# A two-block transformer kernel: some work around the first gathered expert rows is put in another order

### Which function is being tuned?

```python
def peer_ffn(h, w_query, sub_keys, expert_u, expert_v):
    def block_fn(hb):                                  # 128 tokens
        q = (hb @ w_query).reshape(t, PEER_HEADS, 2, PEER_HALF)
        s = jnp.einsum('thpc,hpnc->thpn', q, sub_keys)
        v1, i1 = lax.top_k(s[:, :, 0], PEER_TOPK)      # 16 of 128
        v2, i2 = lax.top_k(s[:, :, 1], PEER_TOPK)
        cand = (v1[..., :, None] + v2[..., None, :]).reshape(...)
        cand_idx = (i1[..., :, None] * PEER_NKEYS + i2[..., None, :]).reshape(...)
        best, pos = lax.top_k(cand, PEER_TOPK)         # 16 of 256
        experts = jnp.take_along_axis(cand_idx, pos, axis=-1)
        gate = jax.nn.softmax(best, axis=-1)
        u, vsel = expert_u[experts], expert_v[experts]
        act = jax.nn.gelu(jnp.einsum('thkd,td->thk', u, hb), approximate=False)
        return jnp.einsum('thk,thkd->td', gate * act, vsel)
# before it, in the block:
#   x = x + mod[:, 2] * (concat([ret_lat, diff_lat]) @ w_out)
#   h2 = rms_norm(x, norm2_g) * (1 + mod[:, 4]) + mod[:, 3]
#   x = x + mod[:, 5] * peer_ffn(h2, ...)
```

### Which lines change?

The choice of unit 1's experts leaves the pieces between the dot products and is run whole after unit 0's choice, ahead of unit 0's gates. Tile 1's sums (TensorE) and root (ScalarE) come after the first eight slots and no longer before them, and tile 1's norm on VectorE after the first part of unit 2's choice. Two parts of the retention output of tile 1 (`outputs(2, (1,))`, `outputs(3, (1,))`) move ahead on TensorE, to either side of tile 0's transposition; with them go the squares on ScalarE and `norm_ret(1, 3)` on VectorE, and `turn_mixed(1)` is done before the last modulation product. GpSimd no longer waits for `mix_ready` at its third gather. The two exponentials of the gates follow each other more closely on ScalarE. No computation is added or left out.

```diff
@@ -828,8 +828,6 @@
                     n = unit * TOPK + i
-                    if n == 2:
-                        pool.wait_ge(mix_ready, NT)
                     if n == GS:
@@ -1039,9 +1037,9 @@
             features_out(0)
-            tile_root(0)
             ret_squares(1)
             head_roots(4, 12, 16)
+            tile_root(0)
             features_out(1)
@@ -1087,8 +1085,9 @@
             scores_out(1)
+            gate_exp(0)
             tokens_turned_out(0)
-            gate_exp(0)
+            gate_exp(1)
             n_step = 1 + PAIR
@@ -1109,11 +1108,8 @@
                 weights(0, 0, i)
-                if i == 0:
-                    gate_exp(1)
                 queries_out(2 + i)
                 scores_out(2 + i)
-            tile_root(1)
@@ -1141,6 +1137,8 @@
                                 (tile_squares, tile_rsqrt)[half](0)
+                    if n_half == 0:
+                        tile_root(1)
                     if n_half == 10:
@@ -1626,6 +1624,7 @@
             norm_diff(1, 2)
+            norm_ret(1, 3)
@@ -1702,7 +1701,6 @@
-                norm_ret(1, 3)
                 v.reciprocal(std_tok, bank[6][:, T + P:T + P + 1])
@@ -1822,6 +1820,8 @@
                 dve.wait_ge(top_expd, unit + 1)
+                if unit == 0:
+                    dve.wait_ge(top_exp, 2)
                 settle()
@@ -1861,8 +1861,6 @@
-                yield from best_keys(1)
-                yield from choose(1)
                 yield from decode(1, 0, TOPK)
@@ -1876,6 +1874,8 @@
             finish_all(decode(0, 8, 8))
+            finish_all(best_keys(1))
+            finish_all(choose(1))
             gates_of(0)
@@ -1889,7 +1889,7 @@
                 if unit == 0:
-                    early = itertools.chain(second_unit(), second_tile(), normed(1), best_keys(ahead), choose(ahead))
+                    early = itertools.chain(second_unit(), second_tile(), best_keys(ahead), normed(1), choose(ahead))
                 elif ahead < UNITS:
@@ -1907,7 +1907,7 @@
                         if unit == 0 and i < TOPK - 2:
-                            advance(early, 4)
+                            advance(early, 2 if i < 8 else 3 if i < 10 else 5)
                         elif i < 9:
@@ -2488,6 +2488,7 @@
             mod_products(pe, 4, (1, 2))
+            outputs(2, (1,))
@@ -2531,6 +2532,7 @@
             turn_mixed(0)
+            outputs(3, (1,)).then_inc(ret_y, 1)
             for n in range(N_OUT):
@@ -2606,13 +2608,11 @@
             key_scores(0)
-            outputs(2, (1,))
-            outputs(3, (1,)).then_inc(ret_y, 1)
             pe.wait_ge(x2_ready, N_OUT)
+            turn_mixed(1)
             pe.wait_ge(x_here, 112)
...
             query(1)
-            turn_mixed(1)
             pe.wait_ge(mod_out, 12)
@@ -2632,7 +2632,6 @@
                 key_scores(2 + i)
-            sums_over_features(pe, sq2[1], N_OUT + 1)
@@ -2645,6 +2644,8 @@
                             query(Q_AT[n_half], (j - 4,))
+                    if n_half == 0:
+                        sums_over_features(pe, sq2[1], N_OUT + 1)
                     if n_half == 9:
...
                         clear(3)
```

### Where does the old version spend its time?

One profiled execution on the slowest core, in us unless ns is written; L12 is line 12 of the kernel. 1 busy time (PEld: TensorE's weight loads), 2 busy tenths in 40 slices (PEclk: granted clock), 3 DMA queues, 4 the chain that ended last, 5 costly groups with the idle time before them and its releaser, 6 DMA issues.

```text
span 1361.1 us, 16375 instructions
## 1 busy us (share of the span) xinstructions
PE 1164.9 (86%) x5988; PEld 714.4 (52%) x5988; DVE 715.2 (53%) x1862; ACT 395.7 (29%) x1096; POOL 289.5 (21%) x275
## 2 busy tenths in 40 slices
PE   6999999988999987778777777778999998777796
PEld 4887878864655632223222323325878875333342
DVE  2365532579667777766767766553752515311112
ACT  2203532243333233333223333222531423000011
POOL 0000000214444444434443444440030000000000
PEclk8999998999999999999999999999999998988999
DMA  9711228589999999999999999997421474999996
GB/s 392 300 68 62 94 101 369 210 372 379 412 421 421 422 421 422 421 422 412 421 422 421 418 422 398 420 418 320 181 94 63 186 294 192 427 425 423 425 385 255
DMA packets 60283, 446.79 MB, mean 328 GB/s; under 512 B 6704, under 2 KB 7088, under 8 KB 10160
## 3 DMA queue, kind: packets, MB, share of 16 engines
q0 software_dynamic: 36864, 268.45, 47.8%
q1 hardware_dynamic: 22912, 175.97, 31.9%
q10 hardware_dynamic: 432, 1.40, 0.3%
HBM read 444.74 MB, written 1.05 MB: 328 GB/s over the span
## 4 chain that ended last, share of the span: by engine, by line
PE 55%; DMA 32%; DVE 6%; ACT 4%; issue 2%; SPq 0%; DVEq 0%; ACTq 0%
DMA arena<-uv_in,arena 25%; PE bank L2600 12%; PE bank L2441 9%; PE bank L2953 4%; PE bank L2707 4%; DMA wring<-moe_in 4%; DVE arena L1904 3%; PE bank L2561 3%; PE bank L2508 2%; PE bank L2912 2%; PE bank L2969 2%; PE bank L2704 2%; PE bank L2939 2%; DMA arena<-moe_in 1%; PE bank L649 1%
## 5 line engine op out<-in xcount | busy, mean ns | idle before, releaser
L2600 PE MATMUL bank<-arena 128*128 128x512 f32 x1024 | 476.0, 608 | 116.8 <-ACT arena L1107 116.8
L823 POOL DMA_INDIRECT arena<-uv_in,arena x256 | 275.0, 1074 | 641.7 <-PE bank L2600 370.3
L1904 DVE CUSTOM_DVE_ANT_0 arena<-arena 128x1024 f32<-128x1024 f32 x256 | 313.5, 1224 | 185.8 <-DMA arena<-uv_in,arena 184.9
L2600 PEld LDWEIGHTS bank<-arena 128*128 128x128 f32 x1024 | 187.4, 192 | 375.6 <-ACT arena L1107 191.8
L1099 ACT ACTIVATE arena<-arena 128x2 f32<-128x2 f32 x128 | 26.2, 205 | 415.5 <-DVE arena L1904 415.3
L2441 PE MATMUL bank<-wring,arena 128*128 128x256 f32 x608 | 134.0, 381 | 1.0 <-DVE arena L1425 1.0
L2441 PEld LDWEIGHTS bank<-wring,arena 128*128 128x128 f32 x608 | 115.1, 191 | 17.9 <-DVE arena L1425 1.1
L1107 ACT ACTIVATE arena<-const,arena 128x128 f32<-128x128 f32 x256 | 86.7, 386 | 0.0
L2953 PE MATMUL bank<-arena 128*32 128x512 f32 x288 | 62.7, 644 | 7.8 <-DMA arena<-moe_in 4.9
L2953 PE MATMUL bank<-wring,arena 128*32 128x512 f32 x288 | 62.7, 636 | 7.0 <-DMA wring<-moe_in 7.0
L1103 ACT ACTIVATE arena<-arena 128x1 f32<-128x1 f32 x256 | 61.4, 287 | 4.2
(11 more groups left out here) (482 smaller groups left out, 1363.5 us busy)
## 6 DMA issues: line engine op xcount, KB each, us to landing
wring<-stream_in SPq DMA_DIRECT2D x63, 1024.0 KB, 9.4
wring<-moe_in SPq DMA_DIRECT2D x14, 2048.0 KB, 17.3
arena<-moe_in SPq DMA_DIRECT2D x26, 1024.0 KB, 17.6
arena<-moe_in SPq DMA_DIRECT2D x12, 2048.0 KB, 18.9
wring<-moe_in SPq DMA_DIRECT2D x13, 1024.0 KB, 14.0
arena<-stream_in SPq DMA_DIRECT2D x4, 1024.0 KB, 19.7
arena<-uv_in,arena POOLq DMA_INDIRECT x256, 12.8
arena<-moe_in SPq DMA_DIRECT2D x4, 512.0 KB, 10.6
```

The lines of the kernel that those rows point to most:

```text
L823: pool.indirect_dma_start(G[:, j, :], None, uv_d, src).then_inc(gathered[j], 16)
L1904: v.tensor_tensor_reduce(out=junk, in0=G[:, j, 0:D], in1=h2[:, t, :], scale=1.0, scalar=0.0, op0=ALU.mult, op1=ALU.add, accum_out=dots[:, ...
L2600: ins = mm(bank[1 + 2 * tile + c][:, :], diag[:, j, :], G[:, j, D + c * 512:D + (c + 1) * 512], start=False, stop=False, skip_group_check= ...
```

### How fast was the old version?

| | before |
|---|---|
| median of 3 runs | 1363.77 us (1362.94 to 1364.66) |
| the profiled execution | 1362.94 us, its span 1361.1 us |
| PE, DVE, ACT, POOL busy, share of the span | 86%, 53%, 29%, 21% |
| DMA rate, 340 to 600 us of the span | 420 GB/s, DMA engines' share 1.01 |
| DMA rate, 249 to 260 us | 1 GB/s, share 0.01 |
| first and second gather issued | 259.50 and 260.93 us |
| ninth gather (n = 8) issued | 287.40 us |
| VectorE idle before unit 0's gates (L1826), ended by ScalarE | 5.97 us, until 274.71 us |
| largest entry of the chain that ended last | DMA, gathers, 25% of the span |

### What happened to the run time?

New time over old: 0.9957, so close to no change.

| | before | after |
|---|---|---|
| median, 6 runs each | 1363.93 us (1362.07 to 1365.92) | 1357.76 us (1356.62 to 1362.15) |
| ratio, 95% interval | | 0.9957 [0.9941, 0.9973] |
| the profiled execution, its span | 1362.94 us, 1361.1 us | 1362.15 us, 1360.3 us |
| start of the fourth modulation product (L649) to the first gather | 218.93 to 259.50, 40.57 us | 226.21 to 264.02, 37.81 us |
| first to last gather issued | 259.50 to 916.1, 656.6 us | 264.02 to 916.6, 652.6 us |

The account below looks back on a forecast made before the run. DMA transfers, saturated at about 420 GB/s, were taken as the bound from the first gathers. 1363.8 - 4.8 + 0.7, with 0.3 us of the second dip, gave about 1359.5; plus 0.3, 1359.8 us (8 in 10: 1356.5 to 1363.2).

Parts of the forecast that it names:

- the second dip: After the main DMA gap, a dip to a share of 0.88 adds 0.6 us of idle; 0.3 us of it was credited.
- The first gather later by 0.7 us: Ahead of the first gather: 1.95 us of moved TensorE work, mostly taken up by two waits, charged as 0.7 us.
- The gap goes, worth 4.8 us and 0.3 us of a second dip, less 0.3 us: After the first eight gathers: 4.8 us of DMA idling goes, with 0.3 us of a dip; 0.3 us charged for VectorE waiting.
- The wait of VectorE for tile 1's root: Before tile 1's norm: the root comes later, so VectorE may stand with dots waiting; 0.3 us added.
- Sums and root moved, and the early choice: At slots 4 to 7: both moves free these slots from about 297 us on, before the queue runs dry, saving 4.8 us.
- the way to the other side: Second-round gathers: root waits behind eight slots, gap only moves by ten microseconds, giving 1365.5 us; slower overall had 7%.
- Saved gap time reaches the end: Behind the gap: all of a saved DMA gap should reach the end, as the share stays near 1.00.

### Why was the prediction right or wrong?

The prediction was 1359.8 us with a range of 1356.5 to 1363.2 us, 4 us less than before. Measured were 1357.76 us, 6.2 us less, and 5.3 us less in a second set of runs. The direction and the range held; one term of the sum had the wrong sign, and the credit was given to the wrong parts of the change. That the number came within about 2 us is partly luck: the start was charged 0.7 us and gave 2.8 us, while the gap was credited 4.8 us and the time from first to last gather fell by 2.0 to 4.0 us, so that the two errors offset each other in part. (The sum for the gap, the start and the second dip is 1359.4 us; it was written as about 1359.5 us.)

**The main cause.** The gain has two halves. The first gather comes 2.8 us sooner (37.8 us after the fourth modulation product instead of 40.6), because two retention parts now fill short idle stretches of TensorE and its clock no longer falls to half during tile 0's output projection: 7.41 us instead of 10.26 us. And the gap in the transfers, 5.8 us of idle DMA between 270 and 360 us, shrinks to 1.45 us in one trace of the changed kernel and 2.6 us in another, because tile 1's sums and root no longer stand before slots 4 to 7, and because the slots come free early enough for that to help. From first to last gather 652.6 and 654.6 us passed in these traces instead of 656.6 us. 2.8 us and 2.0 to 4.0 us make 4.8 to 6.8 us, against 5.3 and 6.2 us in the medians.

**The first gather later by 0.7 us: this is the step that failed.** The prediction took 1.95 us of TensorE work as moved onto the path of the first gather, and let two waits of 0.72 and 0.74 us take up most of it. That arithmetic is sound at full clock; with the two parts computed early, the projection started 8.10 us after the fourth modulation product instead of 8.00 us, so they cost 0.1 us. But the row on which it rested showed 10.26 us for matmuls that take 7.41 us at full clock, and the granted clock in the windows behind those waits was 0.50. With the same two parts computed twice, so that nothing came sooner and TensorE only had 1.95 us more to do, the first gather came at 37.82 us all the same. The median fell by 3.0 us, with an interval of the ratio that just holds no change ([0.9965, 1.0009]), so it is the trace that shows this. In all traces with the early parts (the change twice, retention parts alone, computed twice, sums with retention parts) this stretch is 37.8 us; in all without them it is 39.1 to 40.6 us, with clocks of 0.50 behind the waits. The shortest of these, 39.1 us, is the one whose projection took 8.80 us. The term was +0.7 us and measured -2.8 us.

By the Trainium skill, "TensorE: Matmul & The Clock Gate", Part 1, the throttled clock is the default state and activity releases it, and how many matmuls run slow is "run-variable". The traces agree in two things: the full clock came back during the unbroken matmuls of the projection, and how much ran slow varied, as the same 64 records took 8.80, 8.97, 10.26 and 10.34 us in the four traces without the early parts. A half-clock stretch from about 208 to 221 us was in some executions and absent in others of the same code; the profiled execution of the changed kernel, the slowest of its six, had it (its mean granted clock was 0.973, that of the other five 0.976 to 0.978).

**The gap goes, worth 4.8 us and 0.3 us of a second dip, less 0.3 us.** The mechanism was right in the changed kernel: the shares at 300 to 310 us went from 0.47 and 0.57 to 1.02 and 1.01, and the gather for slot 4 waited 2.00 us instead of 7.80 us. The size was smaller than forecast, since dips remain between 320 and 340 us: 3.2 to 4.35 us less idle by the traces, where 4.8 were expected, and 2.0 to 4.0 us less from first to last gather (652.6 and 654.6 us instead of 656.6 us). The wait of VectorE for tile 1's root, for which 0.3 us were charged, was 1.07 and 1.03 us in the two traces.

**Sums and root moved, and the early choice, named as the two that bring this.** Half of that did not hold. With the sums moved alone the kernel was 2 us slower by the medians: the root then waited for eight slots, and the wait that makes the gap ended 56.5 us after the first gather instead of 45.3 us. This is the way to the other side that the prediction named, a gap that only moves by ten microseconds. With the choice moved alone it was 1.6 us slower; VectorE reached tile 1's norm sooner and waited 6.87 us there instead of 4.18 us. Both together gave the time of before. With the sums and the retention parts, and no early choice, it was 5.1 us faster. So what makes the moved sums pay are the retention parts, which the prediction took for a cost alone. They free the first slots sooner: the ninth gather is issued 27.9 us after the first before (287.40 less 259.50), and 23.9 us after it in every kernel with the whole retention move. About half of these 4 us, 1.9 us, is the parts themselves, which no longer stand between the first query and the slots. The other 2.0 us are a wait: before, ScalarE could copy the modulation rows only after tile 1's transposition, and TensorE stood 1.72 us for them; with the transposition moved ahead this wait is gone. For the gather that needs slot 4's buffer the two moves add up: it came 45.3 us after the first gather before, 40.4 us with the sums moved, and 36.4 us with the sums and the retention parts. The early choice does not change the ninth gather's time (27.9 us with the choice alone). Added to sums and retention parts it shortens VectorE's wait for the root from 3.17 to 1.07 and 1.03 us, but what it adds to the gain, 0.1 to 1.0 us between medians of different sets, is within the scatter.

**Saved gap time reaches the end.** From the last gather's issue to the end of the span were 445.0 us before and 443.3 to 443.8 us in all traces with the early parts, over a first gather at 256.7 to 264.0 us; in the other traces it was 443.4 to 445.9 us. Nothing in the stages behind took the gain back, but single traces differ there by up to 2.6 us, so differences of 1 us between parts can't be placed.

**What stays open.** Why the sums alone and the choice alone are slower by 2.0 and 1.6 us, and not just equal, isn't shown. Their idle DMA time is within 0.4 us of before's, and from first to last gather they took 658.7 and 657.3 us instead of 656.6 us. The idle time isn't a full account: with sums and choice together it was 4.35 us instead of 5.8 us, and the time between first and last gather was still 1.7 us longer. Which of the two filled waits keeps the clock up was not separated either. With the sums moved alone the clock fell some 3 us before the second wait began, so the second isn't needed for a fall; the retention parts computed early always filled both.

### What carries over to other kernels?

A matmul group that takes longer than the same group elsewhere is a clock to be looked up, and the waits just ahead of it may be worth more than their own length: work that fits into them can be free, or better than free. When a step is moved from before a ring's slots to behind them, ask what then waits for it; the gap may only move unless the slots come free sooner as well. A part of a change that costs time alone can pay beside another, as the moved sums did (2.0 us slower alone, while with the retention parts the kernel was 5.1 us faster), so judge parts by leaving one out of the whole, not only by adding one to the kernel before.

### What did the runs show of the hardware?

In all four traces of kernels without the early parts TensorE stood idle twice for about 0.7 us (0.72 and 0.74 us in the kernel before), and the granted clock fell from full to 0.50 before the second of these waits or during it, and stayed there for 3.4 to 6.9 us. In the kernel before, this cost 2.85 us in one group of matmuls, 10.26 us instead of 7.41 us. In five traces in which eight matmul records filled each of them, the clock stayed at 1.00 from 224 to 240 us. With 1.95 us of useless work more, TensorE gave the next stage its data 2.75 us sooner. I had also not expected that the same code would, in some executions, show another half-clock stretch of some 13 us; it moved the first gather by about 6 us (264.02 and 258.26 us in two traces of the changed kernel) and explains why single spans of this kernel can't be compared without their clock.
